# Relative-position rows over 128 contraction rows, built by one broadcast multiply

### What does this kernel compute?

```python
def sliding_window_sink_attention(q, k, v, sinks, rel_bias):
    ...
    bias = rel_bias.astype(jnp.float32)[t5_bucket(jnp.maximum(dist, 0))]
    bias = bias.transpose(2, 0, 1).reshape(B_KV_HEADS, B_GROUP, BLOCK, 2 * BLOCK)
    logits = jnp.where(mask[None, :, None, None], logits + bias, jnp.float32(-1e30))
    ...

def hybrid_layer(x, ...):
    h = rms_norm(x, pre_g)
    proj = h @ w_in            # (4096 x 1024) @ (1024 x 2816)
    ...                        # gMLP branch A, attention branch B, both gated
    y = jnp.concatenate([y_a, y_b], axis=-1) @ w_out
    return x + rms_norm(y, post_g)
```

### What does the change do?

onehot and rel are loaded twice, one copy under the other, by four transfers in place of two. rel is split into its high and low part as a table of 64x8; one multiply with both operands broadcast then writes all of 64x8x128 of rel_rows. rel_rows has 128 partitions; VectorE sets the other 64 to zero as its first instruction. The two summing matmuls read 128 partitions of ones and of rel_rows. The semaphores are renamed to suit, and the cut part of the diff is only that.

```diff
--- before.py
+++ after.py
@@ -130,10 +130,11 @@
 
         over = ExitStack()
         bias_rows = sb(over, "bias_rows", [P, H, P])
-        rel_rows = sb(over, "rel_rows", [2 * BUCKETS, H, P], F32R)
-        onehot = sb(over, "onehot", [BUCKETS, P])
+        rel_rows = sb(over, "rel_rows", [P, H, P], F32R)
+        onehot = sb(over, "onehot", [2 * BUCKETS, P])
         ones = sb(over, "ones", [P, P], F32R)
-        rel = sb(over, "rel", [BUCKETS, H])
+        rel = sb(over, "rel", [2 * BUCKETS, H])
+        rel_parts = sb(over, "rel_parts", [2 * BUCKETS, H], F32R)
         over.close()
         over = ExitStack()
         yt = sb(over, "yt", [P, 2, 2, KT, P], F32R)
...
@@ -277,8 +278,10 @@
                 sp.dma_start(xt_raw[:, 1, k, :], x_tiles[k]).then_inc(xt_in[k], 16)
                 sp.dma_start(wq_raw[:, wq_place(k), 1, :], wq_rows[k]).then_inc(wq_in[k], 16)
                 if k == 3:
-                    sp.dma_start(onehot[:, :], bucket_onehot).then_inc(buckets_in, 16)
-                    sp.dma_start(rel[:, :], rel_bias).then_inc(buckets_in, 16)
+                    for c in range(2):
+                        rows = slice(BUCKETS * c, BUCKETS * c + BUCKETS)
+                        sp.dma_start(onehot[rows, :], bucket_onehot).then_inc(onehot_in, 16)
+                        sp.dma_start(rel[rows, :], rel_bias).then_inc(rel_in, 16)
             for slot in range(SLOTS):
                 sp.dma_start(x_places[slot], x_rows[slot]).then_inc(rows_in[slot], 16)
             for g, i in SPLITS:
@@ -423,10 +426,11 @@
             def sum_rel(half):
 
                 if half == 0:
-                    pe.wait_ge(rel_lo_set, H)
+                    pe.wait_ge(rel_rest_set, 1)
+                    pe.wait_ge(rel_rows_set, 1)
                 else:
                     pe.wait_ge(rows_set, 1)
-                pe.matmul(proj_b[:, :], ones[0:2 * BUCKETS, :],
+                pe.matmul(proj_b[:, :], ones[:, :],
                           rel_rows[:, GH * half:GH * half + GH, :].rearrange("b h j -> b (h j)"),
                           start=True, stop=True).then_inc(rel_summed, 1)
 
@@ -904,15 +908,16 @@
                                   ring_part(ring, g, i, 0).bitcast(F32), ALU.subtract).then_inc(w_lo_set, 1)
 
             def spread_rel():
-                dve.wait_ge(buckets_in, 32)
-                for h in range(H):
-                    dve.tensor_scalar(rel_rows[0:BUCKETS, h, :], onehot[:, :], rel[:, h:h + 1], None,
-                                      ALU.mult).then_inc(rel_hi_set, 1)
-                dve.wait_ge(rel_hi_set, H)
-                for h in range(H):
-                    dve.scalar_tensor_tensor(out=rel_rows[BUCKETS:2 * BUCKETS, h, :], in0=onehot[:, :],
-                                             scalar=rel[:, h:h + 1], in1=rel_rows[0:BUCKETS, h, :].bitcast(F32),
-                                             op0=ALU.mult, op1=ALU.subtract).then_inc(rel_lo_set, 1)
+
+                low = slice(BUCKETS, 2 * BUCKETS)
+                dve.wait_ge(rel_in, 32)
+                link(dve.tensor_copy(rel_parts[:, :], rel[:, :]))
+                link(dve.tensor_tensor(rel_parts[low, :], rel[low, :], rel_parts[low, :].bitcast(F32), ALU.subtract))
+                dve.wait_ge(onehot_in, 32)
+                dve.tensor_tensor(rel_rows[0:2 * BUCKETS, :, :],
+                                  onehot[:, :].unsqueeze(1).to_broadcast([2 * BUCKETS, H, P]),
+                                  rel_parts[:, :].bitcast(F32).unsqueeze(2).to_broadcast([2 * BUCKETS, H, P]),
+                                  ALU.mult).then_inc(rel_rows_set, 1)
 
             def copy_rel(half):
                 dve.wait_ge(rel_summed, half + 1)
@@ -1118,6 +1123,7 @@
                         dve.scalar_tensor_tensor(out=xs[:, t % 2, a:e], in0=y_gained[:, t % 2, a:e], scalar=rstd_y,
                                                  in1=xs[:, t % 2, a:e], op0=ALU.mult, op1=ALU.add).then_inc(out_set, 1)
 
+            dve.memset(rel_rows[2 * BUCKETS:P, :, :].bitcast(F32), 0.0).then_inc(rel_rest_set, 1)
             dve.wait_ge(gain_in, 16)
             for k in range(KT):
                 split_qkv(k)
```

More of the change, by code:

```diff
@@ L177, in sem @@
             return ctx.enter_context(nc.semaphore(name))
[L179 to L182, removed]
+        gain_in, ident_in, consts_in, onehot_in, rel_in, sinks_in, ws_in, bias_out, bias_in, halo_in = (sem(s) for s in (
+            "gain_in", "ident_in", "consts_in", "onehot_in", "rel_in", "sinks_in", "ws_in", "bias_out", "bias_in", "halo_in"))
+        ones_set, keys_set, ws_masked, rel_rest_set, rel_rows_set, rel_summed, rows_set = (sem(s) for s in (
+            "ones_set", "keys_set", "ws_masked", "rel_rest_set", "rel_rows_set", "rel_summed", "rows_set"))
         ws_hi_set, ws_lo_set, v_hi_set, v_lo_set, z_used = (sem(s) for s in (
```

### What does the profiler show before the change?

How to read it: one execution, slowest core, us unless ns; L and a number is a source line. 1 busy time by engine, 2 the same in 40 slices (tenths; PEclk the granted TensorE clock), 3 DMA queues, 4 the chain that set the end, 5 groups by cost and what they waited for, 6 DMA issues and landing times.

```text
span 213.3 us, 2741 instructions; the slowest of 8 cores (210.4 to 213.3 us)
## 1 busy us (share of the span) xinstructions
PE 201.9 (95%) x1006; PEld 167.6 (79%) x1006; DVE 144.3 (68%) x257; ACT 115.7 (54%) x215; POOL 59.1 (28%) x61
## 2 busy tenths in 40 slices
PE   8699999999999989998999999999999999999980
PEld 6388988888888858876878788878888788888870
DVE  0579925828699997899977997849752737261423
ACT  4276675508999539892894761658414652311120
POOL 1030001052000790199609814939100000000003
PEclk9889999999999999999999999999999999999997
DMA  5999999989100670000480202774028402322202
GB/s 108 293 321 263 353 311 306 283 234 269 40 0 3 132 261 0 0 3 0 109 280 6 101 2 80 200 144 171 0 45 197 151 3 98 98 98 98 101 0 98
DMA packets 12685, 28.06 MB, mean 132 GB/s; under 512 B 1360, under 2 KB 1776, under 8 KB 12672
## 3 DMA queue, kind: packets, MB, share of 16 engines
q1 hardware_dynamic: 11664, 25.26, 39.9%
q0 software_dynamic: 720, 2.17, 4.0%
q10 hardware_dynamic: 288, 0.46, 0.8%
HBM read 25.26 MB, written 2.62 MB: 131 GB/s over the span
## 4 chain that ended last, share of the span: by engine, by line
PE 74%; DVE 16%; POOL 4%; DMA 3%; issue 1%; ACT 0%; POOLq 0%; SPq 0%; DVEq 0%
PE wide L412 21%; PE proj_b L412 14%; PE proj_a L412 13%; PE wide L450 8%; PE pv L453 4%; DVE ring L903 3%; PE proj_a L450 3%; DMA wq_raw<-in_w_in 3%; PE wide L453 3%; PE pv L549 2%; POOL probs_t L347 2%; DVE v_act L1044 1%; PE wide L514 1%; DVE q_stack L954 1%; PE wide L406 1%; PE pv L412 1%
## 5 line engine op out<-in xcount | busy, mean ns | idle before, releaser
L412 PE MATMUL wide<-ring,yt 128*128 128x512 f32 (+1 forms) x216 | 44.9, 367 | 0.0
L412 PEld LDWEIGHTS wide<-ring,yt 128*128 128x128 f32 x216 | 37.2, 189 | 6.9 <-DVE ring L903 0.4
L903 DVE TENSOR_TENSOR ring<-ring_raw,ring 128x1024 fp32r<-128x1024 f32 x24 | 30.7, 1301 | 8.0 <-ACT ring L634 7.9
L412 PE MATMUL proj_b<-ring,xt 128*128 128x512 f32 x144 | 35.3, 393 | 0.0
L412 PE MATMUL proj_a<-ring,xt 128*128 128x512 f32 x144 | 35.1, 393 | 0.0
L634 ACT ACTIVATE ring<-ring_raw 128x1024 fp32r<-128x1024 f32 x24 | 24.8, 1056 | 11.6 <-DMA ring_raw<-in_w_out 8.1
L412 PEld LDWEIGHTS proj_b<-ring,xt 128*128 128x128 f32 x144 | 26.6, 188 | 5.4
L412 PEld LDWEIGHTS proj_a<-ring,xt 128*128 128x128 f32 x144 | 26.6, 188 | 5.3
L342 POOL TENSOR_SCALAR_AFFINE_SELECT probs_t<-probs_t 128x512 fp32r<-128x512 f32 x16 | 13.3, 831 | 41.9 <-ACT probs_t L634 41.9
L450 PE MATMUL wide<-xt,wq 128*128 128x512 f32 x72 | 21.4, 403 | 1.8 <-DVE wq L889 1.8
L757 ACT ACTIVATE squares_out<-wide 128x512 f32<-128x512 f32 (+1 forms) x9 | 4.9, 548 | 27.2 <-PE wide L412 27.2
(11 more groups left out here) (140 smaller groups left out, 328.8 us busy)
## 6 DMA issues: line engine op xcount, KB each, us to landing
ring_raw<-in_w_in SPq DMA_DIRECT2D x16, 512.0 KB, 6.6
ring_raw<-in_w_out SPq DMA_DIRECT2D x8, 512.0 KB, 5.5
xs<-in_x_rows SPq DMA_DIRECT2D x6, 512.0 KB, 6.5
wq_raw<-in_w_in SPq DMA_DIRECT2D x7, 384.0 KB, 9.8
xt_raw<-in_x_turned SPq DMA_DIRECT2D x7, 320.0 KB, 9.2
out<-xs SPq DMA_DIRECT2D x7, 256.0 KB, 2.1
zb_t<-in_x_rows SPq DMA_DIRECT2D x2, 512.0 KB, 17.1
u_act<-in_x_rows SPq DMA_DIRECT2D x1, 512.0 KB, 18.2
```

The lines of the kernel that those rows point to most:

```text
L412: ins = pe.matmul(target, stationary(part), moving(w), start=(first and part == 0 and w == 0), stop=(last and part == 1))
L903: dve.tensor_tensor(ring_part(ring, g, i, 1), ring_part(ring_raw, g, i, 1), ring_part(ring, g, i, 0).bitcast(F32), ALU.subtract).then_inc( ...
```

### What were the times without the change?

| what | value |
|---|---|
| times, 3 runs | median 215.17 us (214.92 to 239.27) |
| profiled execution, span of the slowest core | 213.3 us (other cores 210.4 to 213.2) |
| TensorE matmul busy (PE) | 201.9 us, 95% |
| TensorE weight load busy (PEld) | 167.6 us, 79% |
| VectorE busy (DVE) | 144.3 us, 68% |
| ScalarE busy (ACT) | 115.7 us, 54% |
| GpSimd busy (POOL) | 59.1 us, 28% |
| chain that ended last | PE 74%, DVE 16%, POOL 4%, DMA 3% |
| TensorE's waits, all listed | 4.6 us: 1.8 on a wq tile, 1.5 on probs_t, 1.0 on ones, 0.3 on q_stack |
| VectorE's low part of a ring pair, 128x1024 | 1301 ns, mean of 24 |
| mean granted TensorE clock, slowest core | 0.986 |
| DMA, first 30 us | 273 GB/s; onehot 16 KB and rel 1 KB, one transfer each |

### What was predicted before the run?

TensorE's matmul stream was taken to bound the kernel. Two sums saving 0.4 us each give 0.8 us; later waits may take back a third, leaving some 0.6 us: 214.6 us, range 213.3 to 215.6.

### Faster or slower?

| | before | after |
|---|---|---|
| median of 20 runs | 215.34 us | 214.45 us |
| lowest and highest | 214.19 to 239.27 | 213.71 to 237.10 |
| span of the slowest core, profiled | 213.3 us | 212.7 us |
| TensorE matmul busy | 201.9 us | 201.0 us |
| VectorE busy, instructions | 144.3 us, 257 | 143.2 us, 245 |

A forecast was written before the change was run, and what follows sets the result against it.

The forecast's parts named there:

- TensorE bounds the kernel here: Whole kernel: TensorE's matmul stream is busy for 201.9 of 213.3 us, with listed waits of 4.6 us.
- a sum costs 0.62 us: TensorE, q, k and v projection: 0.97 us around a sum against 0.35 us without; 0.4 us for the row-count passage.
- the rival, that they belong to the change of bank and operand: At the sums: the 0.4 us stay, and two further transfers delay the loads behind them, for 215.5 us.
- a third of 0.8 us would be taken back by later waits: After the sums: later waits for VectorE and GpSimd may take back a third, leaving some 0.6 us.
- one broadcast multiply takes 1.2 us: VectorE's relative-position rows: 1,024 elements per partition take about 1.2 us, estimated from 1301 ns for 128x1024 subtractions.
- VectorE's 2.2 freed us: VectorE's relative-position rows: some 2.2 us come free off the critical path and are worth nothing.
- the freed time turns into a longer wait for the sum: VectorE, ahead of the sum: it idled 1.33 us there before, and the freed 2.2 us lengthen that wait.
- the doubled transfers cost under 0.1 us: Loads of onehot and rel: doubling adds 17 KB to a stream of 273 GB/s, under 0.1 us.

The follow-up runs named there:

- its second run: The whole change again, unaltered, on another chip, against the kernel before on that chip: ratio 0.9977, median 213.77 us.
- the five kernels built on it: Changed kernel with 64-row sums; eight 64-row matmuls apart; eight 128-row apart; eight 64-row in a row; VectorE's multiply three times: ratios 1.0035, 1.0207, 1.0043, 1.0054, 1.0005.

### Why was the prediction right, and where it missed?

The kernel went from 215.34 to 214.45 us, a ratio of 0.9966 (0.9950 to 0.9982), or 0.73 us; the prediction said 214.6 us, 0.6 us less than the 215.17 us that it knew.

The main cause of the measured outcome is that TensorE no longer changes between 128 and 64 contraction rows in the middle of a dense stream of matmuls. At each of the two sums (the matmuls with ones that add up the relative-position rows) the way from the matmul before to the second one behind went from 0.97 to 0.59 us, 0.38 us, 0.76 us in all. Eight extra matmuls over 64 rows, each alone among 128-row ones, made the mean of the eight cores' spans 3.07 us longer than the same eight over 128 rows, 0.38 us for each; all eight in a row paid it once. And the widened sums alone, with VectorE's sixteen instructions kept, took 213.89 us where the whole change took 213.77 us and the kernel before 215.21 us on the same chip; in the mean of the cores, which scatters less, these are 210.67, 210.77 and 211.40 us.

- That TensorE bounds the kernel here, and that a saving in its stream reaches the end: right. The mean of the eight cores' spans fell by 0.63 us with the whole change and by 0.73 and 0.55 us, on two chips, with the widened sums alone, of 0.76 us saved, each with an error of some 0.1 us.
- That a sum costs 0.62 us, of which 0.4 us belong to the change of row count: right, 0.38 us, and the rival, that they belong to the change of bank and operand, fell with the 0.59 us after, where bank and operand are the same as before.
- That a third of 0.8 us would be taken back by later waits: neither shown nor excluded. In the mean of the cores 0.63 us are left of the 0.76 with the whole change, and 0.47 to 0.73 us in the partial kernels with widened sums, each with an error of some 0.1 us. And 0.8 us less a third is 0.53 us, which the prediction wrote as 0.6. In the time of the slowest core the interval, 0.4 to 1.1 us, is too wide to tell.
- That one broadcast multiply takes 1.2 us (1.22 us measured) and that VectorE's 2.2 freed us (2.3 measured) are worth nothing: right. With VectorE's part of the change alone and sums over 64 rows the kernel had a ratio of 1.0035 (0.9995 to 1.0075). The 1.2 us were said to follow from subtractions of the same length that take 1.30 us, which would have given 1.3 us.
- That the freed time turns into a longer wait for the sum: this step missed. On the slowest core after, VectorE waited 0.67, 0.68 and 1.22 us for ScalarE's high parts of tiles 5 and 6, which waited for loads, and then came to the copy of the sum with no idle time at all, where it had idled 1.33 us before. The freed time was lost earlier than forecast, to the loads. The step had taken the slowest core for all: before, VectorE idled ahead of this copy on two of eight cores only.
- That the doubled transfers cost under 0.1 us: neither shown nor excluded. The whole change, with four of them, lies 0.10 us above the widened sums alone with two, in the mean of the cores, with errors of 0.06 us on each. The traces hint at more: ScalarE's work on tile 3, ahead of the small loads, began at 13.85 us in the mean of the 24 cores with two small loads and at 13.91 us in that of 32 cores with four; on tile 5 behind them at 18.74 and 19.12 us, and on tile 6 at 21.95 and 22.73 us (errors 0.1 us, on tile 6 0.2 to 0.3 us). The means of single kernels overlap for tile 6 (21.7 to 22.3 and 22.2 to 23.4 us), and no run changed the loads alone.

In two partial kernels with 128-row sums the slowest core showed none of the gain that the mean of the cores showed: the widened sums alone on their first chip (ratio 0.9996, mean 0.55 us down) and the changed kernel with VectorE's multiply done three times (1.0005, 0.47 us down). For the first, the granted TensorE clock listed with the runs goes far to account for it: the slowest core of each run had 0.984 in the mean of 7 runs, against 0.988 in 16 runs of the kernel before, and over these runs a core with 0.01 less clock had a span 1.4 to 1.7 us longer. By an estimate from these numbers that is 0.6 to 0.8 us, as much as the change saves. On the second chip, where the same kernel did gain, the two clocks were 0.989 and 0.990. For the second kernel the two clocks are equal (0.9865), and the trace of its slowest core has a wait of 1.5 us for a late load, twice what the change saves; whether that holds for its other runs is not shown.

What stays open: in the traces of the changed kernel, of its second run and of the five kernels built on it, six cores of 56 show the second sum held up for VectorE's copy, by 0.3 to 2.0 us; in VectorE's order that copy stands behind low parts of tiles 5 to 7, whose loads came late there. Of the 24 cores of the kernel before and of the widened sums alone none does. Spread over all 56 cores this is 0.12 us. Six of 56 against none of 24 can still be chance, and whether the four loads have a part in it was not tried.

### What carries over to other kernels?

In a dense stream of matmuls look at the row count of each small helper matmul, not only at its columns: one that contracts fewer rows than its neighbours can cost more in the passage than in the work, and zero rows beside its data can be the cheaper way. Read such a cost from starts, over a stretch that begins one matmul before and ends two behind, since the busy time of one record (0.50 against 0.40 us) shows only part of it. And where the saving is some tenths of a us, judge it by the mean of all cores' spans (error 0.05 to 0.13 us here) beside the slowest core's time, whose granted clock should be compared too, or magnify it by repeating the suspected step.

### What did the hardware show?

The passage from 128 to 64 contraction rows and back cost 0.38 us on every core, in the two sums and in the eight extra matmuls alike (0.97 us where the 128-row kernels have 0.59). In it no weight load runs ahead of its matmul, while within one row count each starts one matmul (0.12 or 0.23 us) early. The Trainium skill, "TensorE: Matmul & The Clock Gate", in its section Part 3: Packing small matmuls — row/col tiling, has a weight load pulled ahead of matmuls in flight when it targets a row group in no conflict or the background weight buffer. The trace agrees within one row count, for loads of all 128 rows too; across the change none was pulled ahead. Eight 64-row matmuls in a row were 0.23 us apart, as 128-row ones are: fewer rows made none of them quicker.
